# Tile 0's first mixer of the second block moved beside the last expert gathers, and an earlier start of another mixer

**Profiler page.** One profiled execution on the slowest core, in us unless ns is written; L12 is line 12 of the kernel. 1 busy time (PEld: TensorE's weight loads), 2 busy tenths in 40 slices (PEclk: granted clock), 3 DMA queues, 4 the chain that ended last, 5 costly groups with the idle time before them and its releaser, 6 DMA issues. The chain is left out here.

```text
span 2464.2 us, 28620 instructions
## 1 busy us (share of the span) xinstructions
PE 2140.0 (87%) x9044; PEld 1120.6 (45%) x9044; DVE 1238.2 (50%) x2854; ACT 781.1 (32%) x2244; POOL 1005.9 (41%) x1111
## 2 busy tenths in 40 slices
PE   5988988778888878898978779779999998999997
PEld 2444554233333434444634224236755546665553
DVE  1355589875545485575685764433522223332222
ACT  2232334233435334353343344332310002421101
POOL 1015666776667656666667677740010000000000
PEclk8989999889999989999999899999899999989999
DMA  9979999999999999999999999993359995327997
GB/s 375 362 294 411 404 407 400 409 406 409 408 405 409 405 365 405 394 383 405 405 409 407 406 409 409 409 358 137 137 195 417 418 417 202 137 103 305 418 417 308
DMA packets 237153, 879.76 MB, mean 357 GB/s; under 512 B 23432, under 2 KB 30088, under 8 KB 214496
## 3 DMA queue, kind: packets, MB, share of 16 engines
q0 software_dynamic: 149648, 544.01, 55.8%
q1 hardware_dynamic: 87376, 334.20, 34.3%
HBM read 877.07 MB, written 1.05 MB: 356 GB/s over the span
## 5 line engine op out<-in xcount | busy, mean ns | idle before, releaser
L2330 DVE CUSTOM_DVE_ANT_0 arena<-arena,PS 128x1024 f32<-128x1024 f32 x512 | 625.2, 1221 | 504.9 <-DMA arena<-in_peer_u_dram,IDX 479.8
L992 POOL DMA_INDIRECT arena<-in_peer_v_dram,IDX x512 | 486.7, 951 | 303.8 <-PE PS L1618 175.8
L1618 PE MATMUL PS<-arena,JK 128*128 128x512 f32 x1024 | 505.2, 630 | 115.0 <-ACT JK L1153 112.5
L1618 PE MATMUL PS<-arena 128*128 128x512 f32 x1024 | 504.2, 630 | 102.7 <-ACT arena L1153 85.2
L989 POOL DMA_INDIRECT arena<-in_peer_u_dram,IDX x512 | 490.6, 958 | 237.5 <-issue 132.8
L1618 PEld LDWEIGHTS PS<-arena,JK 128*128 128x128 f32 x1024 | 190.4, 198 | 380.7 <-issue 353.1
L1618 PEld LDWEIGHTS PS<-arena 128*128 128x128 f32 x1024 | 192.2, 200 | 361.5 <-issue 331.9
L1140 ACT ACTIVATE ACTV<-DOT 128x1 f32<-128x1 f32 x512 | 102.8, 201 | 761.5 <-DVE DOT L2330 761.2
L2042 PE MATMUL PS<-arena,HT 128*64 128x256 f32 x2048 | 235.1, 382 | 11.3 <-DMA arena<-in_w_up_dram 6.6
L2042 PEld LDWEIGHTS PS<-arena,HT 128*64 128x64 f32 x2048 | 148.4, 137 | 87.9 <-issue 17.0
L1148 ACT ACTIVATE GACT<-ACTV,GATE 128x1 f32<-128x1 f32 x512 | 150.8, 295 | 19.9 <-DVE GATE L2318 2.2
(11 more groups left out here) (396 smaller groups left out, 2003.5 us busy)
## 6 DMA issues: line engine op xcount, KB each, us to landing
arena<-in_w_gate_dram SPq DMA_DIRECT2D x64, 1024.0 KB, 17.0
arena<-in_w_up_dram SPq DMA_DIRECT2D x64, 1024.0 KB, 19.2
arena<-in_w_down_dram SPq DMA_DIRECT2D x64, 1024.0 KB, 20.4
arena<-in_w_ada_dram SPq DMA_DIRECT2D x16, 2048.0 KB, 12.1
arena<-in_w_in_dram SPq DMA_DIRECT2D x11, 2048.0 KB, 19.4
arena<-in_peer_wq_dram SPq DMA_DIRECT2D x10, 2048.0 KB, 19.0
mod<-in_w_ada_dram SPq DMA_DIRECT2D x8, 2048.0 KB, 9.1
arena<-in_w_out_dram SPq DMA_DIRECT2D x6, 2048.0 KB, 18.8
```

The costliest lines, as they stand in the source:

```text
L992: pool.indirect_dma_start(out=GV[b], out_offset=None, in_=v_rows, in_offset=off).then_inc(v_loaded[b], 16)
L1618: last = pe.matmul(PO[:, half, :], DIAG[n % DIAGS], GV[BUF[n]][:, half * 512:(half + 1) * 512], start=(j == 0), stop=False, skip_group_che ...
L2330: dve.tensor_tensor_reduce(GU[BUF[n]], GU[BUF[n]], HP[tt].rearrange("p b n -> p (b n)"), 1.0, 0.0, ALU.mult, ALU.add, DOT[:, s:s + 1]).the ...
```

**Starting point.**

- median of 3 runs: 2462.77 us
- the profiled execution's own time: 2466.16 us
- its span: 2464.2 us
- TensorE busy: 2140.0 us (87%)
- VectorE, ScalarE, GpSimd busy: 1238.2, 781.1, 1005.9 us
- moved by DMA: 879.76 MB, mean 357 GB/s
- gathers (the software queue): 544.01 MB

**Computes.**

```python
# first block, each layer, tokens in two tiles of 128
x = x + g1 * (y @ w_out[l])                    # pooled and windowed attention
uc = jnp.take(u, ec, axis=0)                   # 128 experts a token
a = jnp.einsum('cd,ced->ce', hc, uc)
act = jax.nn.gelu(a, approximate=False) * gc
vc = jnp.take(v, ec, axis=0)
out = jnp.einsum('ce,ced->cd', act, vc)
# second block, the mixer of each layer
proj = xn @ w_in                               # 1024 x 1960: fq, fk, fv (512 each), rest 424
fox = causal_block_attention(fq, fk, fv, log_f_cum)       # 8 heads of 64, in blocks of 128
q = (rms_norm_2(c_q, q_norm) @ w_uq); kv = (rms_norm_2(c_kv, kv_norm) @ w_ukv)
mla = causal_block_attention(q, k, v)                     # 8 heads of 64 + 32 (rotary)
h = h + jnp.concatenate([rms(fox), rms(mla)], -1) @ w_o
h = h + hierarchical_moe(rms_norm_2(h, ffn_norm[l]), ...) # 32 experts
```

**Change tried.** Tile 0 of the second block's first mixer is computed wholly beside the last gathers, through its normed output (`byT`); after the last slot come its output product and all of tile 1. The four input chunks of that mixer are loaded once for each tile. Parameters and constants that the mixer needs are loaded and set earlier, scratch is moved, and the code of the two layers' mixers is split into `tile1_of_first` and `tiles_of_second`. The second layer's first mixer of the first block starts 18 slots earlier, and its first two query products are spread over eight slots each.

```diff
-IN_AT = {41: 0, 46: 1, 50: 2}
-OUT_AT = {91: 0, 95: 1}
-FIRST_WQ_AT = {105: (0, 0, 1), 110: (0, 1, 1)}
+IN_AT = {23: 0, 28: 1, 32: 2}
+OUT_AT = {73: 0, 78: 1}
+FIRST_WQ_AT = {88: (0, 0, 8), 98: (0, 1, 8)}
...
-REST_AT = 71
-QUERIES_AT = 80
 PIECES = 8
+B_ROWS_AT = 14
+REST_AT, FQ_AT, FK_AT, FV_AT = 16, 24, 35, 44
+LOW_RANK_AT = 43
+UQ_AT, UKV_AT = (52, 53), (54, 55)
+FSC_AT, MSC_AT = (56, 57), (67, 68)
+QMT_AT, KMT_AT = 63, 64
+FPT_AT, FPV_AT, MPT_AT, MPV_AT = 72, 75, 82, 85
+BYT_AT = 102
...
-for _l in range(DEPTH):
-    CHUNKS += [(("bin", _l, 3), 0), (("bin", _l, 0), 2), (("bin", _l, 1), 1), (("bin", _l, 2), 3),
-               (("bout", _l, 0), 0), (("bout", _l, 1), 7)]
+CHUNKS += [(("bin", 0, 3, 0), 2), (("bin", 0, 0, 0), 0), (("bin", 0, 1, 0), 2), (("bin", 0, 2, 0), 0),
+           (("bout", 0, 0), 0), (("bin", 0, 3, 1), 2), (("bin", 0, 1, 1), 1), (("bin", 0, 0, 1), 3), (("bin", 0, 2, 1), 2),
+           (("bout", 0, 1), 7),
...
-                for b in range(2):
-                    if name == ("bin", 0, 2 - b):
-
-                        sp.wait_ge(expert_added, max(n for n in range(len(BUF)) if BUF[n] // 2 == 2 + b) + 1)
+                if name == ("bout", 0, 0):
+
+                    sp.wait_ge(expert_added, len(BUF) - RING)
+                if name in (("bin", 0, 1, 1), ("bin", 0, 0, 1)):
+
+                    sp.wait_ge(expert_added, max(n for n in range(len(BUF)) if PAIR_SLOTS[BUF[n] // 2 - 2] == CH[name][1]
+                                                 and BUF[n] >= RING // 2) + 1)
...
+            def tile1_of_first():
+                product_out(0, 0, 0, False)
+                pe.wait_ge(sums_read, 2 * TT * DEPTH)
+                keep_busy(4)
+                turn_rows("bhT", 0, 1)
+                taken(pe, ("bhT", 0, 1, 1))
+                rows_by(("rest", 0, 1), ("bin", 0, 3, 1), 1, REST, True)
+                heads_by(("fk", 0, 1), ("bin", 0, 1, 1), 1, True)
+                heads_by(("fq", 0, 1), ("bin", 0, 0, 1), 1, True)
+                turn_low_rank(0, 1, 1)
+                for c in range(2):
+                    queries_up(0, 1, c)
+                for c in range(2):
+                    keys_up(0, 1, c)
+                pe.wait_ge(decay_ready, 2)
+                scores_of("f", 0, (1,), fox_score, fox_decay(DECAY1))
...
+                scores_of("m", 0, (1,), mla_score)
+                rows_by(("fv", 0, 1), ("bin", 0, 2, 1), 1, 512, True)
+                turn_attention("f", 0, 1, S_B1)
+                taken(pe, ("fv", 0, 1))
+                values_of("f", 0, 1, turned, fox_value)
+                turn_attention("m", 0, 1, S_M[1])
+                values_of("m", 0, 1, turned, mla_value)
+                product_out(0, 0, 1, False)
+                turn_rows("byT", 0, 1)
```

**Estimate beforehand.** It took the DMA to bound the kernel while rows are gathered and TensorE after the last gather. The sum -38 + 15 - 3 = -26 us gave 2437 us, 8 times in 10 between 2418 and 2456.

**After the run.** The kernel now needs 1.1% less time.

The kernel after takes 2433.68 us (median of 4 runs, 2431.74 to 2435.06) against 2461.94 for the kernel before timed beside it (2458.35 to 2464.19): 28.3 us less, a ratio of 0.9894 with a 95% interval of 0.988 to 0.9909. The profiled executions differ by a little more, 2464.2 against 2433.3 us of span.

The account below looks back on a forecast made before the run.

Parts of the forecast that it names:

- 38 us won behind the gathers: After the last gather, tile 1's output product was to come some 41 us earlier, less 3 us: 38 us.
- 15 lost to traffic: Input weights read once per tile: about 10 plus 5 us lost at 409 GB/s.
- 3 won by the earlier mixer: Second layer's earlier mixer may remove part of the dip at 1040 to 1060 us: 4.7 us at most, counted 3.
- Half of the key and value products: Behind the gathers, half of the 14.05 us key product and 13.90 us value product goes: about 14 us.
- Tile 0's attention and low-rank work: Tile 0's part of the 62 us from first low-rank to first output product: estimated 20 us, fillers included.
- The output product of tile 0: One output product of tile 0, 7.13 us, starts before the last sums are read.
- 3 us were taken off: Behind the gathers, VectorE and ScalarE have less to hide behind for a single tile: 3 us less gain.
- 10 us beside the gathers and 5 at their tail: Two more whole chunks beside the gathers, 4.2 MB; 3.8 MB at the tail, perhaps half delaying them.
- slots that lose 0.35 us each: Tile 0's softmax chain holds back ring buffers in 128 gather slots: 45 us more, 2482 us; slower given 0.08.

**Why the prediction was right.**

The forecast was 2437 us, from 38 us won behind the gathers, 15 lost to traffic and 3 won by the earlier mixer: 26 us less. The kernel takes 2433.68, 28.3 us less than before. The mechanism was right, TensorE work moved out of a stretch that TensorE holds and paid for in traffic; that the sum comes this close is in part luck, because several terms missed and cancelled.

**Main cause: TensorE work left the stretch that TensorE holds.** Between the last gathered sum and the first expert matmul it was busy 152.56 of 163.92 us before, and 108.58 of 118.27 after. Some 5.6 of these 45.6 us are a slower clock of the profiled execution before; 40 are the change's, since the unchanged instructions took 158.35 us there in the run that only started the other mixer earlier. With the move alone, the other mixer (second layer, first block) on its old slots, the kernel took 2435.54 us, ratio 0.9901 against 0.9894 for the whole change. With 13.64 us of discarded products put into the stretch it grew by 12.1 us, and the kernel by 12.9.

**The terms of that sum.** Half of the key and value products was forecast at 14 us: the key product went from 14.05 to 7.38 and the value product from 13.90 to 7.03, 13.5 us together. Tile 0's attention and low-rank work was estimated at 20 us; from the first low-rank product to the first output product the time fell from 62.0 to 39.8 us although tile 1's value product now lies inside with 7.3 us (its 7.03 and the wait behind it), so 29.5 us went. About 4.6 of these are the slower clock of the profiled execution before (the same instructions took 57.4 us with only the other mixer moved); the rest, 25, is still more than 20. The output product of tile 0 was counted with 7.13 us, as starting before the last sums are read. It starts at 1669.52, with the last sum, and takes the place of discarded matmuls there: from the last sum to tile 1's remainder product 9.4 us pass, 8.4 before. From the first output product left behind the attention to that of tile 1 the time became 3.6 us shorter instead of 7; 2.4 of the missing 3.4 are the clock, for that product took 9.47 us where the others of its size take 7.03.

**The step that failed: 3 us were taken off because VectorE and ScalarE would have less to hide behind with a single tile.** TensorE's idle time in the stretch went from 11.4 to 9.7 us, and its discarded matmuls from 14.5 to 7.6. Probably the order of the products of tile 1 (keys, queries, then scores, with the value product put behind the scores) covers what the other tile covered before; no run tried another order.

**Traffic: right in kind, right in size only with another cost.** 10 us beside the gathers and 5 at their tail were forecast; the gathers end 18.4 us later in the profiled execution, and 15.2 and 14.5 us later in the two runs with the move alone and with the discarded products. In the last tile 4.4 MB more at 409 GB/s are 10.8 of 14.5 us. With 7.0 MB of loads left out the last tile's gathers took 9.5 us less, and the last sum came 12.7 us earlier. What was missed is that TensorE shares in it: in 40 us of the slots of tile 0's low-rank products and scores it is busy 39.70 us and the DMA drops from 409 to 370 GB/s, 40 x (1 - 370/409) = 3.8 us.

**The other way out, slots that lose 0.35 us each, did not come.** It was feared that tile 0's softmax chain would hold up the gather slots (a slot fetches one row of `u` and one of `v` for each token; VectorE takes its dot, TensorE adds it to the sum), 45 us in all. The lost rate in the last tile is worth 3.7 us over 128 slots, 0.03 us each. The slots are 2.56 us apart and TensorE's own sum takes 1.96 of it; products spread in eighths over eight slots fit in, and only the low-rank products and the scores, where a slot gets up to 2 us more, do not. In the kernel after an eighth of the value product (the second row) lies between two sums that start 2.57 us apart; a score slot puts 2 us between them, and then TensorE runs three sums without a pause:

```profile
1461.80 1.88 PE L1822 MATMUL PS<-arena 128*128 128x512 f32 x4
1463.51 1.02 PE L1832 MATMUL PS<-arena,HT 128*128 128x512 f32 x2
1464.37 1.88 PE L1822 MATMUL PS<-arena 128*128 128x512 f32 x4
...
1486.79 1.02 PE L1886 MATMUL PS<-mod,ONES 128*128 128x512 f32 x2
1487.75 1.16 PE L1881 MATMUL PS<-mod 64*128 64x128 f32 x8
1488.83 5.42 PE L1822 MATMUL PS<-arena 128*128 128x512 f32 x12
```

**The earlier mixer: 3 us forecast, no gain that can be told from noise.** Moved alone it gave 2458.33 us, ratio 0.9994 (0.9978 to 1.0009); taken out of the whole change it cost 1.9 us (2435.54 against 2433.68), also within the noise. The forecast 3 us are neither shown nor excluded. The dip in the traffic that it removed, at 1040 to 1060 us, came back as a wait in the tile before, where the dot of slot 48 starts 13.4 us later and that of slot 112 only 3.2.

So two misses, the 3 us taken off and the attention work estimated 5 us too low, stand against the output product, which brought 3.6 - 1.0 = 2.6 us and not 7, and against little or nothing from the earlier mixer. Put together from the traces, 40 us won and 14.5 to 18.4 us lost make 22 to 26 us, at the lower end of what the times allow (28.3, between 22 and 30); the rest is not attributed.

**What to carry to other kernels.**

Where one stretch is held by the DMA and the next by TensorE, work moved from the second into the first is paid in the coin of the first: price it first by its bytes (here 10.8 of 14.5 us), and then check slot by slot whether the matmuls fit. Splitting a product of two tiles in two stages means reading its weights twice; here 8.0 MB and 15 to 18 us at the gathers bought 40 us behind them. A dip in the traffic that an earlier start removes is a gain only when the end of the stretch moves too: look at the start times of the same slot in both traces.

**What the runs showed of the hardware.**

TensorE's clock fell in the same instructions in one execution and less in another. In the kernel before it had waited 1.95 us for VectorE and then worked through transposes and 64-column products; in the 20 us from 1740 on the granted clock was 0.57, and 16 records of 64 columns took 3.64 us where 16 had taken 1.90 shortly before. With the same instructions and only an earlier part of the kernel changed it was 0.85 in these 20 us, and the stretch from the last sum to the experts was 5.6 us shorter. Half the rate is the lower of its two levels, 1.2 and 2.4 GHz. The rows of the kernel before:

```profile
1734.29 1.90 PE L1838 MATMUL PS<-mod,arena 128*128 128x64 f32 x16
...
1739.90 6.96 PE L1838 MATMUL PS<-mod,arena 128*128 128x64 f32 x32 [1.95 <-DVE arena L2619]
...
1748.58 3.64 PE L1838 MATMUL PS<-arena 128*128 128x64 f32 x16
```

In the kernel after the clock fell at the corresponding place: after a wait of 1.32 us for VectorE and 64-column products, the output product of 16 records took 9.47 us, and 9.01 and 8.75 in the runs with the move alone and with the discarded products, where the same product takes 7.03 elsewhere. The kernel before varied from 2452.07 us at a mean granted clock of 0.957 to 2466.90 at 0.949, so a single pair of profiles is good to some us here.

The DMA moved 409 GB/s in the gathers and 418 in the expert stages. The Trainium skill (Perfetto Trace Analysis, Roofline) bounds a core that is active alone by its 16 DMA engines, about 435 GB/s together; the trace agrees, staying below that.
